# The gate row of the first output projection: multiplied into the projection's result instead of into its weights

## The chip, the cores and the metric

The kernel runs on one core of one Trainium2 chip. The metric is the device time of one execution in microseconds; less is better. TensorE (PE) does the matrix products into the PSUM banks PB0 to PB7, VectorE (DVE) and ScalarE (ACT) do the elementwise work, GpSimd (POOL) issues the gathers and a little elementwise work, and SyncE (SP) issues the weight loads.

## The reference

Two transformer-like blocks follow one another on 256 positions with 1024 features. What matters here lies in the first block, between its attention half and its expert layer:

```python
        mixed = (g_attn * y_attn + g_pool * y_pool) @ w_out[layer]
        x = x + gate1 * mixed

        h2 = rms_norm(x, g_norm2[layer]) * (1.0 + scale2) + shift2
        x = x + gate2 * peer_ffn(h2, w_peer_q[layer], peer_subkeys[layer], peer_u[layer], peer_v[layer])
```

`gate1` is a row of 1024 numbers, one for each output feature, worked out from the condition vector `c`. `peer_ffn` scores keys with `h2 @ w_peer_q`, picks 128 experts for each position, and gathers a row of `u` and a row of `v` for each.

## The kernel before, in words

Everything is float32. The 256 positions are two tiles of 128 (t = 0, 1), the 1024 features eight chunks of 128 (`DC` = 8). Weights stream through `ring`, four slots in SBUF. A piece of weights is a unit, and a slot is loaded again by SP as soon as PE has told `unit_done` for the unit in it (L420). `w_here` tells that a load has landed. Each engine has a program written out by hand, and runs it in that order; semaphores tie the engines together. A helper `tell` counts a semaphore up behind an instruction and has the same engine wait for it before its next one; `link` is `tell` on an engine's own semaphore.

The stage around the change:

- **Up-projections.** For each of the eight chunks `dc`, PE multiplies the attention and the pooled branch by their weights (L771). DVE multiplies the two results by their gates (L1451, L1452) and adds them into `mixT[:, dc]` (L1453).
- **Scaling of the weights.** After chunks 3, 5 and 7, DVE also multiplies a piece of `w_out` where it lies in the ring by the row `gate1`, which stands in `brow[:, 0]` (L1458): one piece after chunk 3, one after chunk 5, two after chunk 7. `wo_scaled` counts the pieces.
- **First output projection.** When all of `mixT` is there, PE multiplies it by `w_out` (L792), tile 0 first, then tile 1; each has 16 products of 128 positions by 512 columns, four with each piece. The trace shows two records for each, 64 in all. For tile 0 it waits before each piece (L788).
- **Residual and norm of a tile** (`wo_residual`, `wo_root`, `h2_row`). DVE adds the two halves of the result, out of PSUM, to `X` (L1493); ACT squares and sums the row (L2140 for tile 0, L2145 for tile 1); DVE and ACT work out the reciprocal root (L1500, L2142 or L2147, L1129 to L1132); DVE scales, weights and shifts the row into `XN` (L1506, L1508); PE transposes it (L780). Tile 0's transposes stand on PE between the second and the third piece of tile 1's projection. ACT and DVE copy the transposed tile to `hT` (L2130, L1513).
- **Query projection and routing.** PE multiplies `hT` by `w_peer_q` (L839; for the first head of tile 0 alone earlier, L808) and the queries by the keys (L826). DVE picks the experts (L1526 to L1568). POOL waits for `route_ready` and gathers, for each position, 128 pairs of rows (L2401). The first gathers of all also wait until buffers that the query projection uses are free. For each gathered pair DVE takes a dot product (L1579), ACT a GELU (L2183), DVE builds a diagonal matrix (L1590), and PE adds the weighted row (L856).

Between the scaling and the first residual DVE also works out sixteen small numbers for the second block (`s5_coefs`, L1292 to L1306). Behind the gathers come four feed-forward layers, a state-space layer and an attention layer; the change doesn't touch them.

Of the kernel before, what the change touches and what calls it, by code (L numbers as in the profile page):

```python
# [16 lines left out]
ALU = mybir.AluOpType  # L17
# [3 lines left out]
P = 128  # L21
D = 1024
# [33 lines left out]
NS = 4  # L56
# [37 lines left out]
UNIT = {(name, i): u for u, (name, i, _) in enumerate(PLAN)}  # L94
# [34 lines left out]
def build(nc, a, out):  # L129
    ctx = ExitStack()  # L130
    with ctx:
        def sb(name, shape, dt=F32):
            return ctx.enter_context(nc.sbuf_tensor(name, shape, dt))

        def sem(name):
            return ctx.enter_context(nc.semaphore(name))


        ring = sb("ring", [P, NS, SLOT])
        X = sb("X", [P, TT, D])  # L140
        XN = sb("XN", [P, TT, D])
# [37 lines left out]
        def part(at, *shape):  # L179
            n = int(np.prod(shape))  # L180
            v = arena[:, at:at + n]
            if len(shape) == 2:
                v = v.rearrange("p (a b) -> p a b", b=shape[1])
            if len(shape) == 3:
                v = v.rearrange("p (a b c) -> p a b c", b=shape[1], c=shape[2])
            return v


        brow = part(0, 4, D)
# [123 lines left out]
        PB = [ctx.enter_context(nc.psum_tensor(f"PB{b}", [P, 512], F32)) for b in range(8)]  # L313
# [10 lines left out]
        w_here = [sem(f"w_here{s}") for s in range(NS)]  # L324
# [6 lines left out]
        var_ready, root_ready, rstd_ready = sem("var_ready"), sem("root_ready"), sem("rstd_ready")  # L331
        r_full, r_kept, gate_scaled = sem("r_full"), sem("r_kept"), sem("gate_scaled")
        sq_act, dg_ready, h2_ready = sem("sq_act"), sem("dg_ready"), sem("h2_ready")
        t0_full, wo_scaled = sem("t0_full"), sem("wo_scaled")
        sq0_act, var0_ready, root0_ready = sem("sq0_act"), sem("var0_ready"), sem("root0_ready")
        h1_act, h1_dve = sem("h1_act"), sem("h1_dve")
        q0_full, q0_done, sc0_full, sc0_done = sem("q0_full"), sem("q0_done"), sem("sc0_full"), sem("sc0_done")
# [12 lines left out]
        x_done = sem("x_done")  # L350
# [145 lines left out]
        def _(pe):  # L496
# [147 lines left out]
            for i in range(2):  # L644
                u = UNIT[("nat", i)]
# [116 lines left out]
            for i in range(4):  # L762
                u = UNIT[("up", i)]
                here(u)
                for c in range(2):
                    dc = 2 * i + c
# [8 lines left out]
            def h2_transposes(t):  # L775

                pe.wait_ge(h2_ready, t + 1)
                for r in range(2):
                    for j in range(4):
                        mm = pe.transpose(PB[H2_BANK[t] + r][:, j * P:(j + 1) * P],  # L780
                                          XN[:, t, (4 * r + j) * P:(4 * r + j + 1) * P], ident[:, :])
                    mm.then_inc(tr_full, 1)

            for t in range(TT):
                for i in range(4):
                    u = UNIT[("wo", i)]
                    if t == 0:
                        pe.wait_ge(wo_scaled, i + 1)  # L788
                    for k in (2 * i, 2 * i + 1):
                        for n in range(2):  # L790
                            o = (k - 2 * i) * D + n * 512
                            mm = pe.matmul(PB[2 + 2 * t + n][:, :], lhsT=mixT[:, k, t * P:(t + 1) * P],  # L792
                                           rhs=ring[:, u % NS, o:o + 512], start=(k == 0), stop=(k == DC - 1))
                    if t:
                        mm.then_inc(unit_done, 1)
                        if i == 1:
                            h2_transposes(0)
                if t == 0:
                    mm.then_inc(t0_full, 1)
# [30 lines left out]
            for i in range(4):  # L830
                u = UNIT[("pq", i)]
# [154 lines left out]
            for i in range(16):  # L986
# [5 lines left out]
                if i == 15:  # L992
                    u = UNIT[("glu", 0)]
# [116 lines left out]
        def _(dve):  # L1110
            v = nc.vector
            count = Count()

            def tell(ins, s):

                ins.then_inc(s, 1)
                dve.wait_ge(s, count.up(s))
# [6 lines left out]
            def link(ins):  # L1124
                tell(ins, dve_link)
# [257 lines left out]
            def keep_rows():  # L1383

                at = 0
                for n in range(1, ROWS_A + 1):
                    _, lo, hi = BROW[n - 1]
                    dve.wait_ge(brow_full, n)
                    tell(v.tensor_copy(flat[:, at:at + hi - lo], PB[6 + n % 2][:, 0:hi - lo]), brow_dve)
                    at += hi - lo  # L1390
# [54 lines left out]
            for dc in range(DC):  # L1445
                i, c = dc // 2, dc % 2
                if c == 0:
                    dve.wait_ge(half_done, HALVES[("up", i)] + 1)
                else:
                    dve.wait_ge(unit_done, UNIT[("up", i)] + 1)  # L1450
                link(v.tensor_tensor(tmp[:, 0, 0:T], PB[c][:, 0:T], sg[:, dc, :], ALU.mult))  # L1451
                link(v.tensor_tensor(tmp[:, 1, 0:T], PB[c][:, T:2 * T], sg[:, DC + dc, :], ALU.mult))  # L1452
                tell(v.tensor_tensor(mixT[:, dc, :], tmp[:, 0, 0:T], tmp[:, 1, 0:T], ALU.add), mixT_done)  # L1453
                for i in ((), (0,), (1,), (2, 3))[dc // 2] if dc % 2 else ():
                    u = UNIT[("wo", i)]
                    dve.wait_ge(w_here[u % NS], 16 * (u // NS + 1))
                    wv = ring[:, u % NS, 0:2 * D].rearrange("p (a b) -> p a b", b=D)
                    tell(v.tensor_tensor(wv, wv, brow[:, 0, :].unsqueeze(1).broadcast_to([P, 2, D]), ALU.mult), wo_scaled)  # L1458

            s5_coefs()  # L1460

# [23 lines left out]
            def wo_residual(t):  # L1485

                if t == 0:
                    dve.wait_ge(t0_full, 1)
                else:
                    dve.wait_ge(unit_done, UNIT[("wo", 3)] + 1)  # L1490
                for n in range(2):
                    xs = X[:, t, n * 512:(n + 1) * 512]
                    tell(v.tensor_tensor(xs, PB[2 + 2 * t + n][:, :], xs, ALU.add), x_done)  # L1493

            def wo_root(t, squared, var_told, rooted, done):

# [13 lines left out]
            def keep_h2(t):  # L1510
# [3 lines left out]
                                   PB[H2_BANK[t] + 1][:, :].rearrange("p (j q) -> p j q", j=4)), h1_dve)  # L1514

            wo_residual(0)
            wo_root(0, (sq0_act, 1), var0_ready, (root0_ready, 1), dve_link)
            h2_row(0)
            keep_h2(0)
            wo_residual(1)  # L1520
            wo_root(1, (sq_act, 2), var_ready, (root_ready, 2), rstd_ready)
            h2_row(1)
# [462 lines left out]
        def _(act):  # L1985
# [125 lines left out]
            exps(0, 1, L1, T, HD ** -0.5)  # L2111
            flat = brow.rearrange("p a b -> p (a b)")
            at = sum(hi - lo for _, lo, hi in BROW[:ROWS_A])
            for n in range(ROWS_A + 1, len(BROW) + 1):
                _, lo, hi = BROW[n - 1]
                act.wait_ge(brow_full, n)
                tell(s.copy(flat[:, at:at + hi - lo], PB[6 + n % 2][:, 0:hi - lo]), brow_act)
                at += hi - lo
# [234 lines left out]
        def _(pool):  # L2353
# [61 lines left out]
            def carry(lo, hi):  # L2415
                _, mag, _, _, _, a0, a1, a2, _, _, cos, sin, a3, _, wr, wi = (s5p[:, k, lo:hi] for k in range(16))
                g.tensor_tensor(a0, wr, cos, ALU.mult)
                g.tensor_tensor(a1, wi, sin, ALU.mult)
                g.tensor_tensor(a2, wr, sin, ALU.mult)
                link(g.tensor_tensor(a3, wi, cos, ALU.mult))  # L2420
                g.tensor_tensor(wr, a0, a1, ALU.subtract)
                link(g.tensor_tensor(wi, a2, a3, ALU.add))
                g.tensor_tensor(wr, wr, mag, ALU.mult)
                tell(g.tensor_tensor(wi, wi, mag, ALU.mult), decay_ready)
# [122 lines left out]
def program(nc, arrays):  # L2547
    args = {n: nc.dram_tensor(f"in_{n}", x.shape, mybir.dt.from_np(x.dtype), kind="ExternalInput").ap()
            for n, x in arrays.items()}
    out = nc.dram_tensor("out_0", (T, D), F32, kind="ExternalOutput").ap()  # L2550
    build(nc, args, out)
# [11 lines left out]
```

## Time and profile before

| | |
|---|---|
| median of 3 runs | 2001.56 us |
| lowest and highest run | 1995.31 and 2004.07 us |
| span of the profiled execution | 1997.5 us |
| share of the span that PE, DVE, ACT, POOL are busy | 89%, 72%, 29%, 20% |
| the gathers, from first issue to the last dot product's end | about 250 to 904 us |

The times shown do not say which execution was profiled, so its own time beside the span is not known; the median of the runs lies 4.06 us above the span. A share of the whole span is an average over stages of quite different kinds. For a change in one stage, the chain of waits in that stage says more: it names at each step the instruction that released the next.

### The profile page before, as it was taken

What the parts mean: (1) busy time and instruction counts of PE and PEld (TensorE: products, weight loads), DVE (VectorE), ACT (ScalarE), POOL (GpSimd) and SP (SyncE); (2) the same over time, 40 slices, a digit from 0 to 9 for tenths busy, and PEclk for the clock granted to TensorE, in tenths of its full rate; (3) what the DMA queues carried; (4) which work ended last, traced back from release to release, by engine and by line L of the source; (5) the groups of instructions that cost most, each with busy time, mean ns of one, the idle gap of its engine ahead of it and who ended that gap; (6) DMA issues with size and microseconds to landing.
All of it is one profiled execution on the core that took longest, in us unless ns stands there. A gap on an engine that the chain in (4) does not pass through costs nothing.

```text
span 1997.5 us, 24316 instructions
## 1 busy us (share of the span) xinstructions
PE 1782.3 (89%) x9244; PEld 1332.3 (67%) x9244; DVE 1432.2 (72%) x2695; ACT 581.8 (29%) x753; POOL 406.2 (20%) x368
## 2 busy tenths in 40 slices
PE   5989897777787778789999898999999999989999
PEld 3768563333333333337889777899989997779998
DVE  7875588888888888867777698465566556867555
ACT  1232120010000110004444310354545444456442
POOL 0020055544444445430000178000000000000000
PEclk9999899988988989899999999999999999999999
DMA  9843399999999999994544431545554553534553
GB/s 394 342 155 108 118 405 421 421 422 421 421 421 421 418 420 414 412 378 162 187 174 173 147 106 65 179 159 188 185 195 158 189 188 137 177 118 159 189 189 116
DMA packets 63851, 502.09 MB, mean 251 GB/s; under 512 B 7200, under 2 KB 7456, under 8 KB 11296
## 3 DMA queue, kind: packets, MB, share of 16 engines
q0 software_dynamic: 37008, 268.98, 32.5%
q1 hardware_dynamic: 25776, 229.40, 31.5%
q10 hardware_dynamic: 992, 2.74, 0.3%
q8 instruction: 43, 0.70, 0.1%
q14 instruction: 32, 0.26, 0.0%
HBM read 500.04 MB, written 1.05 MB: 251 GB/s over the span
## 4 chain that ended last, share of the span: by engine, by line
PE 58%; DVE 18%; DMA 15%; issue 4%; ACT 3%; POOL 1%; SPq 0%; DVEq 0%; ACTq 0%; POOLq 0%
PE PB L874 20%; PE PB L885 9%; PE PB L856 8%; DMA arena<-in_uv,eidx 8%; DMA ring<-in_uv,eidx 7%; PE PB L665 3%; DVE arena L1579 2%; PE PB L554 2%; PE PB L601 2%; PE PB L1014 2%; ACT gu_hi L2205 1%; PE PB L839 1%; PE PB L771 1%; PE PB L792 1%; PE PB L962 1%
## 5 line engine op out<-in xcount | busy, mean ns | idle before, releaser
L856 PE MATMUL PB<-arena 128*128 128x512 f32 x604 | 306.3, 666 | 91.5 <-DVE arena L1590 91.5
L874 PE MATMUL PB<-h_hi,gu_hi 128*128 128x256 f32 x1344 | 378.6, 282 | 5.0 <-DVE gu_lo L1630 5.0
L874 PE MATMUL PB<-h_hi,gu_lo 128*128 128x256 f32 x1344 | 377.5, 281 | 0.0
L874 PE MATMUL PB<-h_lo,gu_hi 128*128 128x256 f32 x1344 | 376.4, 280 | 0.0
L1630 DVE TENSOR_TENSOR gu_lo<-ring,gu_hi 128x2048 fp32r<-128x2048 f32 x85 | 194.9, 2293 | 158.4 <-ACT gu_hi L2205 158.1
L856 PEld LDWEIGHTS PB<-arena 128*128 128x128 f32 x604 | 125.1, 213 | 272.0 <-issue 149.1
L2401 POOL DMA_INDIRECT arena<-in_uv,eidx x193 | 222.5, 1153 | 336.4 <-PE PB L856 207.1
L1579 DVE CUSTOM_DVE_ANT_0 arena<-arena,XN 128x1024 f32<-128x1024 f32 x187 | 223.2, 1222 | 67.9 <-DMA arena<-in_uv,eidx 67.8
L874 PEld LDWEIGHTS PB<-h_hi,gu_hi 128*128 128x128 f32 x1344 | 254.3, 189 | 12.6 <-DVE gu_lo L1630 9.8
L874 PEld LDWEIGHTS PB<-h_lo,gu_hi 128*128 128x128 f32 x1344 | 252.2, 188 | 2.7
L874 PEld LDWEIGHTS PB<-h_hi,gu_lo 128*128 128x128 f32 x1344 | 253.3, 188 | 0.0
L2205 ACT CAST gu_hi<-ring 128x2048 fp32r<-128x2048 f32 x84 | 160.4, 1910 | 151.9 <-DVE a_lo L1652 151.8
L2183 ACT ACTIVATE gl<-dots 128x4 f32<-128x4 f32 x62 | 12.7, 205 | 438.5 <-DVE dots L1579 438.4
L885 PE MATMUL PB<-dn_hi,a_hi 128*128 128x512 f32 x352 | 138.9, 395 | 0.1
L885 PE MATMUL PB<-dn_lo,a_hi 128*128 128x512 f32 x352 | 138.3, 393 | 0.0
L885 PE MATMUL PB<-dn_hi,a_lo 128*128 128x512 f32 x352 | 137.4, 390 | 0.0
L856 PE MATMUL PB<-ring,act_gs 128*128 128x512 f32 x168 | 87.5, 670 | 39.6 <-DVE act_gs L1590 39.6
L1635 DVE TENSOR_TENSOR dn_lo<-ring,dn_hi 128x1024 fp32r<-128x1024 f32 x88 | 107.0, 1215 | 0.0
L1640 DVE TENSOR_TENSOR act_gs<-PB,XN 128x256 f32<-128x256 f32 x88 | 37.3, 424 | 94.4 <-PE PB L874 93.1
L2213 ACT ACTIVATE act_gs<-act_gs 128x256 f32<-128x256 f32 x88 | 36.9, 420 | 233.5 <-DVE act_gs L1640 233.5
L2401 POOL DMA_INDIRECT ring<-in_uv,eidx x63 | 80.6, 1279 | 93.3 <-PE PB L856 83.1
L856 PEld LDWEIGHTS PB<-ring,act_gs 128*128 128x128 f32 x168 | 34.0, 210 | 91.7 <-DVE act_gs L1590 54.1
(407 smaller groups left out, 2967.7 us busy)
## 6 DMA issues: line engine op xcount, KB each, us to landing
ring<-in_ffn SPq DMA_DIRECT2D x88, 1536.0 KB, 6.5
arena<-in_ada SPq DMA_DIRECT2D x23, 768.0 KB, 9.7
ring<-in_qkv SPq DMA_DIRECT2D x12, 1024.0 KB, 4.8
ring<-in_zg SPq DMA_DIRECT2D x8, 1024.0 KB, 6.0
ring<-in_s5b SPq DMA_DIRECT2D x8, 1024.0 KB, 4.8
ring<-in_ada SPq DMA_DIRECT2D x4, 1536.0 KB, 14.0
ring<-in_up SPq DMA_DIRECT2D x4, 1024.0 KB, 4.8
ring<-in_wo SPq DMA_DIRECT2D x4, 1024.0 KB, 4.9
```

The lines of the kernel that those rows point to most:

```text
L554: mm = pe.matmul(PB[c][:, 0:T], lhsT=w_chunk(u, c, k), rhs=src[:, k, :], start=(k == 0), stop=(k == DC - 1))
L601: mm = pe.matmul(PB[2 + 2 * t + n][:, :], lhsT=h[:, k, t * P:(t + 1) * P], rhs=w[:, w_part % 2, o:o + 512], start=(k == 0 and m == 0), sto ...
L665: mm = pe.matmul(PB[c][:, 0:T], lhsT=w_chunk(u, c, k), rhs=hT[:, k, :], start=(k == 0), stop=(k == DC - 1))
L856: mm = pe.matmul(PB[2 + 2 * t + h][:, :], lhsT=diag(n), rhs=uv[n % UVB][:, 1, h * 512:(h + 1) * 512], start=False, stop=False, skip_group_ ...
L874: mm = pe.matmul(PB[j % 2][:, b * T:(b + 1) * T], lhsT=w[:, j % 2, o:o + P], rhs=h[:, k, :], start=(k == 0 and m == 0), stop=(k == DC - 1 ...
L885: mm = pe.matmul(PB[2 + 2 * t + h][:, :], lhsT=x[:, j % 2, t * P:(t + 1) * P], rhs=w[:, j % 2, h * 512:(h + 1) * 512], start=False, stop=( ...
L1014: mm = pe.matmul(PB[2 + 2 * (m % 2) + t][:, :], lhsT=h[:, k, t * P:(t + 1) * P], rhs=w[:, w_part % 2, (k % 4) * 512:(k % 4 + 1) * 512], st ...
L1579: v.tensor_tensor_reduce(out=u[:, 0, :], in0=u[:, 0, :], in1=XN[:, t, :], scale=1.0, scalar=0.0, op0=ALU.mult, op1=ALU.add, accum_out=dots ...
L1630: v.tensor_tensor(gu_lo[:, j % 2, :], ring[:, (u0 + j) % NS, 0:2 * D], gu_hi[:, j % 2, :].bitcast(F32), ALU.subtract).then_inc(gu_lo_done, 1)
L1635: v.tensor_tensor(dn_lo[:, j % 2, :], ring[:, (u0 + j) % NS, 2 * D:3 * D], dn_hi[:, j % 2, :].bitcast(F32), ALU.subtract).then_inc(dn_lo_d ...
L2205: s.copy(gu_hi[:, j % 2, :], ring[:, u % NS, 0:2 * D]).then_inc(gu_hi_done, 1)
L2401: g.indirect_dma_start(uv[j].rearrange("p a d -> p (a d)"), None, a["uv"], bass.IndirectOffsetOnAxis(ap=eidx[:, t, h * PK + i:h * PK + i + 1],
```

## The change

The four multiplications of `w_out` in the ring by the gate row are taken out of the up-projection loop. PE now waits for the landing of each piece where it waited for its scaling. The residual of each tile, which added the projection's result to `X` in one instruction per half, now multiplies the result by the gate row into `XN` (not in use there at that time) and then adds `XN` to `X`. Lines behind L1453 have moved up by four or five in the changed kernel.

```diff
@@ PE, first output projection
                     if t == 0:
-                        pe.wait_ge(wo_scaled, i + 1)
+                        here(u)
@@ DVE, behind the up-projections
                 tell(v.tensor_tensor(mixT[:, dc, :], tmp[:, 0, 0:T], tmp[:, 1, 0:T], ALU.add), mixT_done)
-                for i in ((), (0,), (1,), (2, 3))[dc // 2] if dc % 2 else ():
-                    u = UNIT[("wo", i)]
-                    dve.wait_ge(w_here[u % NS], 16 * (u // NS + 1))
-                    wv = ring[:, u % NS, 0:2 * D].rearrange("p (a b) -> p a b", b=D)
-                    tell(v.tensor_tensor(wv, wv, brow[:, 0, :].unsqueeze(1).broadcast_to([P, 2, D]), ALU.mult), wo_scaled)
@@ DVE, wo_residual
                 for n in range(2):
-                    xs = X[:, t, n * 512:(n + 1) * 512]
-                    tell(v.tensor_tensor(xs, PB[2 + 2 * t + n][:, :], xs, ALU.add), x_done)
+                    cs = slice(n * 512, (n + 1) * 512)
+                    link(v.tensor_tensor(XN[:, t, cs], PB[2 + 2 * t + n][:, :], brow[:, 0, cs], ALU.mult))
+                    tell(v.tensor_tensor(X[:, t, cs], X[:, t, cs], XN[:, t, cs], ALU.add), x_done)
```

On PE the order stays; here are the first products of the output projection, tile 0, and what each waits for (`w_here1` is the landing of a load in ring slot 1):

```order
-L792 MATMUL PB<-ring,arena 128x512 [waits wo_scaled,mixT_done]
+L792 MATMUL PB<-ring,arena 128x512 [waits w_here1,mixT_done]
 L792 MATMUL PB<-ring,arena 128x512 x3
-L792 MATMUL PB<-ring,arena 128x512 [waits wo_scaled]
+L792 MATMUL PB<-ring,arena 128x512 [waits w_here2]
```

The wait for DVE's scaling became a wait for the load; the wait for `mixT` in front of the first product is still there.

On DVE, this is the residual of tile 0 and the start of its norm (`t0_full` is told by the last product of tile 0):

```order
-L1493 TENSOR_TENSOR X<-PB,X 128x512 [waits t0_full,s5p_ready]
-L1493 TENSOR_TENSOR X<-PB,X 128x512 [waits x_done]
-L1500 TENSOR_SCALAR stat<-stat 128x1 [waits sq0_act,x_done]
+L1488 TENSOR_TENSOR XN<-PB,arena 128x512 [waits t0_full,s5p_ready]
+L1489 TENSOR_TENSOR X<-X,XN 128x512 [waits dve_link]
+L1488 TENSOR_TENSOR XN<-PB,arena 128x512 [waits x_done]
+L1489 TENSOR_TENSOR X<-X,XN 128x512 [waits dve_link]
+L1496 TENSOR_SCALAR stat<-stat 128x1 [waits sq0_act,x_done]
```

Two instructions became four, each waiting for the one before, all of them ahead of the norm; tile 1 has the same.

## Rows read from the trace of the kernel before

**Rows 1.** The page: the span, and the busy time of PE and DVE.
```profile
span 1997.5 us, 24316 instructions
PE 1782.3 (89%) x9244; PEld 1332.3 (67%) x9244; DVE 1432.2 (72%) x2695; ACT 581.8 (29%) x753; POOL 406.2 (20%) x368
```

**Rows 2.** Chain of waits, 195 to 330 us: start, length, what held the end.
```profile
198.61 0.43 DVE arena L1451
...
199.53 0.43 DVE arena L1453
...
200.01 20.87 PE PB L792 x48
220.88 1.03 PE PB L780 x8
221.90 6.88 PE PB L792 x16
...
228.88 0.70 DVE X L1493
...
230.39 1.16 ACT XN L2145 x2
...
238.44 7.80 PE PB L839 x32
...
272.05 1.74 PE PB L826 x8
```

**Rows 3.** DVE, 186 to 204 us, in order of time; in brackets idle time before, releaser.
```profile
186.18 2.29 DVE L1458 TENSOR_TENSOR ring<-ring,arena 128x2048 f32<-128x2048 f32 x1
...
198.61 0.42 DVE L1451 TENSOR_TENSOR arena<-PB,arena 128x256 f32<-128x256 f32 x1 [1.86 <-PE PB L771]
...
203.36 2.29 DVE L1458 TENSOR_TENSOR ring<-ring,arena 128x2048 f32<-128x2048 f32 x1 [1.08 <-DMA ring<-in_wo]
```

**Rows 4.** The same view, 214 to 222 us: tile 0's residual, norm, transposes.
```profile
214.12 1.42 DVE L1493 TENSOR_TENSOR X<-PB,X 128x512 f32<-128x512 f32 x2 [4.89 <-PE PB L792]
...
217.47 11.66 SPq L420 DMA_DIRECT2D ring<-in_pq  x4
...
219.53 1.22 DVE L1508 TENSOR_TENSOR XN<-XN,arena 128x1024 f32<-128x1024 f32 x1
219.85 0.19 PEld L792 LDWEIGHTS PB<-ring,arena 128*128 128x128 f32 x1 [0.24 <-issue]
220.81 0.86 PEld L780 LDWEIGHTS PB<-ident,XN 128*128 128x128 f32 x8 [0.76 <-DVE XN L1508]
```

**Rows 5.** DVE, 906 to 909 us: the expert layer's residual of tile 1.
```profile
906.05 0.69 DVE L1465 TENSOR_TENSOR arena<-PB,arena 128x512 f32<-128x512 f32 x1 [2.06 <-PE PB L856]
906.77 0.69 DVE L1466 TENSOR_TENSOR X<-X,arena 128x512 f32<-128x512 f32 x1
...
908.95 2.29 DVE L1630 TENSOR_TENSOR gu_lo<-ring,gu_hi 128x2048 fp32r<-128x2048 f32 x1
```

**Rows 6.** POOL, first gather, in order of time.
```profile
250.36 1.20 POOL L2401 DMA_INDIRECT arena<-in_uv,eidx  x1 [100.12 <-DVE eidx L1564]
```

**Rows 7.** Busy by stretch: us, PE, PEld, DVE, ACT, POOL (records), granted clock, DMA, GB/s.
```profile
198.50:200.00 1.50, 0.01 (x1) 0.00 (x0) 1.28 (x4) 0.00 (x0) 0.00 (x0) 1.00 0.62 87
200.00:220.00 20.00, 19.99 (x47) 9.01 (x48) 11.57 (x26) 1.35 (x3) 0.00 (x0) 1.00 0.18 65
230.50:232.50 2.00, 0.06 (x1) 0.00 (x0) 0.43 (x3) 1.51 (x4) 0.00 (x0) 1.00 0.90 377
...
235.50:238.40 2.90, 1.97 (x8) 1.57 (x8) 0.73 (x3) 0.58 (x1) 0.00 (x0) 0.50 0.00 0
238.40:243.20 4.80, 4.75 (x19) 4.59 (x20) 4.35 (x20) 0.27 (x1) 0.00 (x0) 0.50 0.00 0
...
246.20:273.80 27.60, 27.52 (x128) 23.97 (x127) 20.56 (x71) 8.20 (x17) 10.54 (x10) 1.00 0.94 365
...
250.00:904.00 654.00, 522.89 (x1133) 227.64 (x1132) 532.59 (x1405) 62.03 (x128) 303.10 (x256) 0.92 1.00 412
```

More of the change, by code:

```diff
@@ L333, in build @@
         sq_act, dg_ready, h2_ready = sem("sq_act"), sem("dg_ready"), sem("h2_ready")
-        t0_full, wo_scaled = sem("t0_full"), sem("wo_scaled")
+        t0_full = sem("t0_full")
         sq0_act, var0_ready, root0_ready = sem("sq0_act"), sem("var0_ready"), sem("root0_ready")
```

## The prediction

> **What bounds the kernel now.** The page says that PE is busy 89% of the span and DVE 72% [rows 1]. From these shares one would guess that taking work off DVE brings little, but they say nothing of a single stage. So I went to the chain of waits, in the stretch around the change [rows 2]. Read it downwards: DVE finishes the last chunk of the mixed branch (L1453, ending at 199.96), PE starts the output projection 0.05 us later and runs 48 of its 64 records without a break, transposes tile 0's normalized row at 220.88, and runs the last 16 records, to 228.78. Then DVE's residual of tile 1 (L1493), the norm, and the query projection (L839, from 238.44) follow one behind the other, up to the last key product at 273.79. None of the four scalings (L1458) is in this chain; both residual instructions of tile 1 are.
>
> Next I looked at what stands around the scalings, in order of time [rows 3]. They take 2.29 us each, four of them. The reader is to see the brackets: behind the third scaling's chunk, DVE still sat idle 1.86 us waiting for PE before the last chunk's first multiplication at 198.61, and the last scaling waited 1.08 us for its weights to land at 203.36. Then I looked at tile 0's residual [rows 4]: DVE had been idle 4.89 us before it. Its row became ready at 220.75 (219.53 + 1.22), and PE's next weight load came at 220.81, while its matmuls in flight ended at 220.88 [rows 2].
>
> **What is removed.** Four multiplications of 2.29 us [rows 3], 9.17 us of DVE work. What lies beside them: the first two end before the next chunk's products need them, the last two run while PE already multiplies. The start of the output projection hangs on the last chunk of `mixT`, which DVE does when PE delivers it (the 1.86 us of idle time), with or without the scaling. The removed wait in front of each piece is replaced by one for the load, whose last lands at 203.36. PE reaches the fourth piece after 24 records. At the pace of 48 records in 20.87 us [rows 2], 0.435 each, this is at 200.01 + 10.4 = 210.4 us. The scaling was done at 205.65 and the load is there at 203.36, so both are early, and PE neither starts nor runs sooner. The small numbers for the second block (L1292 to L1306) move ahead by some 2 us and end in what was already idle time. I cost the whole removal at nothing. If that cover were gone, it would be a gain of at most 2.29 us, one scaling ahead of the projection's start.
>
> **What is added.** Per tile, the two instructions of the residual become four in a row. The same four, on the same shapes, stand in the expert layer's residual [rows 5]: a multiplication out of PSUM and an addition, 0.69 us each, twice. From the first start at 906.05 to the next instruction at 908.95 they take 2.90 us, 0.725 each with the semaphore between them. The old pair runs at the same pace, 0.70 and a few hundredths of issue each [rows 2], so 1.45 us. The addition is thus 1.45 us for each tile.
>
> - Tile 0. DVE has no work that waits behind it but the norm. The row is ready at 222.20 instead of 220.75. In the kernel before, PE's transposes were released with 0.1 us or less to spare: the row's end and PE's arrival stand at 220.81 and 220.88 [rows 2, 4]. So all of it is seen: PE sits idle about 1.45 us before tile 0's transposes, and the last 16 records of tile 1's projection come 1.45 us later.
> - Tile 1. It starts 1.45 us later and takes 1.45 us more, and it is in the chain [rows 2]. ACT's squares, the root, the scaled row, the transposes and the query projection follow 2.90 us later.
>
> **Who waits for that.** On SP, the loads of the query weights wait for ring slots. All four pieces are issued by 229.13 (217.47 + 11.66) [rows 4]; two of them come 1.45 us later, for products that start at 238.44 and run past 260, so that stays hidden. On POOL, nothing stands before the first gather; it waits 100.12 us for DVE's indices [rows 6]. DVE starts the routing right behind the copy of tile 1, so the first gather comes at about 253.3. Later first-round gathers wait for PE's query products, also 2.90 us later. From there the transfers run at 412 GB/s with the DMA engines busy at 1.00 up to 904 us [rows 7]: there is no slack in which a late start is made good. What follows the gathers waits for their end.
>
> **The sum.** 0 for the removal, 2 x 1.45 = +2.90 us for the residuals. On the profiled span of 1997.5 us that makes 2000.4. The shown times do not say which execution was profiled, so I put the same 2.90 us on the median of 2001.56, which lies 4.06 above the span: **2004.5 us**, +0.14%.
>
> Here the Trainium skill would give another price. In "VectorE: DVE Perf Modes", the section on the TRN2 errata, a table puts an instruction at 58 cycles plus one for each element from SBUF and at 120 plus one out of PSUM, at 0.96 GHz; for 512 elements I estimate 0.594 and 0.658 us from it, and the added time would be 2 x (2 x (0.594 + 0.658) - 2 x 0.658) = 2.38 us before issue gaps, instead of 2.76. The rows show 0.69 us for both [rows 5], so the table's difference between the two sources is not seen here and the sum goes by the rows.
>
> **The rivals.**
>
> *The low clock lasts longer (slower than before).* PE is idle around tile 1's norm, and its granted clock, 1.00 at 230.50 to 232.50, is 0.50 (the lower level of 1.2 GHz) at 235.50 to 243.20, and 1.00 again from 246.20 on [rows 7]. The query projection begins in the low part. The change lengthens the time in which PE does little by 1.45 us, and adds a gap of 1.45 us before tile 0's transposes. If the clock then stays low through the query and key products, the 27.60 us from 246.20 to 273.80, which are PE's and in the chain, would take up to as much again: 2004.5 + 27.6 = 2032 us. It decides from the point at which over 7.1 us are lost, which is 14 us more at the low level; then it is slower by more than 0.5%. Against it: a gap of 1.50 us before the projection (198.50 to 200.00) left the clock at 1.00 in the next 20 us [rows 7], and in the kernel before the clock was back 7.8 us after the query projection began, at the latest.
>
> *The low clock is shorter.* If the rise comes no later although the work comes 2.90 us later, less of it runs slowly. At most, the 1.97 us of transposes and 4.75 us of products at 0.50 would halve [rows 7], 3.4 us back: 2001.1 us. In "TensorE: Matmul & The Clock Gate", Part 1, the Trainium skill says that the number of matmuls run slowly after a start differs between runs of the same kernel, which would allow either of these two; no two runs stand side by side here.
>
> *Half of it is hidden.* If PE's break before tile 0's transposes is not real (ends of matmuls are modelled), tile 0's 1.45 us could lie beside products still in flight: 2003.0 us. Against it, the weight load of these transposes waited 0.76 us for DVE [rows 4].
>
> *The scaling was in the way after all.* Then up to 2.29 us come back, 2002.2 us. Against it, DVE's idle time before the last chunk [rows 3].
>
> **How the numbers follow.** Forecast (+2.90) 0.68; low clock shorter 0.10; half hidden 0.07; scaling in the way 0.04; low clock longer 0.08, of which 0.05 reaches past 0.5%; a fall of over 0.5% that no row gives, 0.03. About 0.5%, 10 us, is what a measurement of this kernel can tell from no change. So: faster 0.03; same 0.68 + 0.10 + 0.07 + 0.04 + 0.03 = 0.92; slower 0.05. For the range, the single runs lay 6.25 below and 2.51 above their median, and I allow a new median half of each. The low end is the case of the shorter low clock, 2001.1 less 3.1, 1998; the high end is the forecast plus 1.3, plus 3.2 for a low clock that lasts some 6 us longer, 2009.
>
> **What would show it right or wrong.** In the profile of the changed kernel there should be no multiplication of ring by row in the up-projection, and the output projection should still start about 200.0. Tile 0's residual should take 2.9 us instead of 1.42, and a gap of about 1.4 us should open on PE before tile 0's transposes, released by DVE. The last product of tile 1 should end near 230.2, the query projection should start near 241.3, the first gather near 253.3, the last gather's work near 907. Should PE start the projection earlier than 199.5, the removal was worth something after all. Should the gap before tile 0's transposes be missing, half the sum falls. Should the first gather come 2.9 us late but the expert layer end on time, the gathers had slack. A time outside of 1998 to 2009 would mean that the clock or the gathers did something that this chain does not hold.

## The result, and the profile after

| | before | changed |
|---|---|---|
| median | 2000.78 us | 2004.13 us |
| lowest to highest of 20 runs each | 1995.31 to 2004.07 | 2002.61 to 2006.11 |
| span of the profiled execution | 1997.5 us | 2000.9 us |

The ratio is 1.0016, 95% interval 1.0009 to 1.0022: the changed kernel is slower by 3.3 us, between 1.8 and 4.4. The forecast was +2.90 us, and 2004.5 us on a median of 2001.56 that three runs had given; over 20 runs that median is 2000.78. The profiled execution of the changed kernel took 2002.67 us, 1.8 more than its span.

The page of the changed kernel shows VectorE with 7.2 us less work than before [rows 1], and a longer span:

```profile
span 2000.9 us, 24312 instructions
PE 1782.0 (89%) x9244; PEld 1333.4 (67%) x9244; DVE 1425.0 (71%) x2695; ACT 581.8 (29%) x753; POOL 402.1 (20%) x368
```

The chain of waits in the same stretch as [rows 2] (start, length, what held the end; lines behind the removed scaling have moved up):

```profile
200.03 14.02 PE PB L792 x32
214.14 0.70 DVE XN L1488
...
222.29 1.09 PE PB L780 x8
223.38 6.88 PE PB L792 x16
230.36 0.70 DVE XN L1488
231.08 0.70 DVE X L1489
231.81 0.70 DVE XN L1488
232.53 0.70 DVE X L1489
233.32 1.16 ACT XN L2141 x2
...
238.50 1.97 PE PB L780 x8
...
241.37 8.24 PE PB L839 x32
...
275.42 1.74 PE PB L826 x8
```

Hold it against [rows 2]. The projection starts at the same time, 200.03 against 200.01. There its first entry ran through 48 records, up to tile 0's transposes. Now it ends after the 32 of tile 0, and VectorE's new instruction (XN, L1488) enters the chain there: tile 0's residual and norm have become what PE waits for. Tile 1's residual is four entries of 0.70 us where two stood.

The instructions in order of time (in brackets idle time before, and who ended it) show the new gap, and where VectorE's freed time went:

```profile
200.01 0.21 DVE L1292 TENSOR_TENSOR s5p<-s5p,base_lo 128x32 f32<-128x32 f32 x1
...
214.14 0.69 DVE L1488 TENSOR_TENSOR XN<-PB,arena 128x512 f32<-128x512 f32 x1 [10.58 <-PE PB L792]
...
222.28 0.85 PEld L780 LDWEIGHTS PB<-ident,XN 128*128 128x128 f32 x8 [2.21 <-DVE XN L1504]
222.29 1.09 PE L780 MATMUL PB<-ident,XN 128*128 128x128 f32 x8 [1.39 <-DVE XN L1504]
...
253.29 1.20 POOL L2397 DMA_INDIRECT arena<-in_uv,eidx  x1 [103.36 <-DVE eidx L1560]
```

VectorE's idle time ahead of the first residual grew from 4.89 us [rows 4] to 10.58. The 5.7 us between are the last two scalings and the wait for a load between them (2 x 2.29 + 1.08, [rows 3]); they are now simply waited through. PE had no idle time ahead of tile 0's transposes and now has 1.39 us. The first gather is issued at 253.29, 2.93 later than [rows 6].

### The profile page after: what moved, and what is told of

Its sections match the earlier page's. It is cut to its first block, busy times and chain, and to the rows that moved or that the text cites. A ratio compares the mean times of both kernels' runs of the same rounds, so it can differ in the third digit from the quotient of the medians.

```text
span 2000.9 us, 24312 instructions
## 1 busy us (share of the span) xinstructions
PE 1782.0 (89%) x9244; PEld 1333.4 (67%) x9244; DVE 1425.0 (71%) x2695; ACT 581.8 (29%) x753; POOL 402.1 (20%) x368
## 3 DMA queue, kind: packets, MB, share of 16 engines
q10 hardware_dynamic: 992, 2.74, 0.4%
HBM read 500.04 MB, written 1.05 MB: 250 GB/s over the span
## 4 chain that ended last, share of the span: by engine, by line
PE 58%; DVE 18%; DMA 15%; issue 4%; ACT 3%; POOL 1%; SPq 0%; DVEq 0%; ACTq 0%; POOLq 0%
PE PB L874 20%; PE PB L885 9%; PE PB L856 9%; DMA arena<-in_uv,eidx 8%; DMA ring<-in_uv,eidx 6%; PE PB L665 3%; DVE arena L1575 2%; PE PB L554 2%; PE PB L601 2%; PE PB L1014 2%; PE PB L839 1%; ACT gu_hi L2201 1%; PE PB L771 1%; PE PB L792 1%; DVE gu_lo L1197 1%
## 5 line engine op out<-in xcount | busy, mean ns | idle before, releaser
L2205 ACT CAST dn_hi<-ring 128x1024 fp32r<-128x1024 f32 x88 | 92.3, 1049 | 5.9 <-PE PB L885 5.6
```

The lines of the kernel that those rows point to most:

```text
L2205: s.copy(dn_hi[:, j % 2, :], ring[:, (u0 + j) % NS, 2 * D:3 * D]).then_inc(dn_hi_done, 1)
```

## The experiments

Times come with the ratio to runs of the kernel before on the same chip, five rounds each. 0.001 is 2 us, and an interval of such a ratio is about 0.002 wide, so a median alone cannot tell 1.4 from 2.9 us. The trace can. Executions differ in when they reach the output projection: from 200.0 to 204.0 us over the fourteen profiles here, with no edit ahead of it except the removed or replaced scaling. Each profile is therefore read from the projection's first record. The table is taken from the traces of all kernels; the last column is the time from the first gather's issue to the expert layer's residual of tile 1.

| kernel | projection's start | to the first gather | to the key products' end | first gather to residual |
|---|---|---|---|---|
| before | 200.01 | 50.35 | 73.78 | 655.69 |
| changed | 200.03 | 53.26 | 77.13 | 657.55 |
| removal alone | 201.36 | 50.35 | 73.94 | 654.37 |
| addition alone | 203.60 | 53.26 | 76.07 | 654.45 |
| tile 0 only | 200.73 | 51.79 | 74.49 | 654.38 |
| tile 1 only | 202.73 | 51.80 | 74.61 | 654.74 |
| halves of tile 1, before | 204.04 | 49.61 | 72.57 | 655.37 |
| halves of both, changed | 200.04 | 50.33 | 73.84 | 655.20 |
| PE kept busy, changed | 203.75 | 56.41 | 77.55 | 654.80 |
| halves and busy, before | 200.15 | 50.93 | 72.07 | 655.36 |
| halves and busy, fewer products | 200.88 | 48.74 | 69.87 | 656.61 |
| busy, fewer products, changed | 203.64 | 52.37 | 73.51 | 655.05 |
| addition, scaling by ones | 203.64 | 53.24 | 76.05 | 654.03 |
| changed, again | 202.69 | 53.25 | 77.10 | 654.87 |

### Removal alone

The changed kernel with the old residual:

```diff
-                    cs = slice(n * 512, (n + 1) * 512)
-                    link(v.tensor_tensor(XN[:, t, cs], PB[2 + 2 * t + n][:, :], brow[:, 0, cs], ALU.mult))
-                    tell(v.tensor_tensor(X[:, t, cs], X[:, t, cs], XN[:, t, cs], ALU.add), x_done)
+                    xs = X[:, t, n * 512:(n + 1) * 512]
+                    tell(v.tensor_tensor(xs, PB[2 + 2 * t + n][:, :], xs, ALU.add), x_done)
```

> The changed kernel with the old residual: the scaling is gone and nothing takes its place, so the gate row is left out of the computation. Theory (the scaling lay wholly beside PE's work, the change costs what the longer residuals cost): 0 against the kernel before, within 1 us; the output projection starts at 200.0, tile 1's last product ends near 228.8, first gather near 250.4. Rival (the scaling was in the way, and its removal gave something back that the residuals then cost twice): 1 to 2.3 us faster.

Measured: 0.9996 (0.9987 to 1.0005), and 50.35 us from the projection's start to the first gather, to the hundredth that of the kernel before. This count begins with the projection and could not see the projection start earlier, which is where the prediction put the 2.29 us that might come back. So the trace has to be read from the first record of the up-projections (L771), which stands ahead of the removed scaling. In the kernel before, then with the removal alone:

```profile
170.64 27.88 PE PB L771 x128
200.01 20.87 PE PB L792 x48
```

```profile
171.99 27.88 PE PB L771 x128
201.36 20.87 PE PB L792 x48
```

It is 29.37 us to the projection in both, and 29.36 or 29.37 in all fourteen profiles. Taking 9.17 us of work off VectorE moved neither the projection's start nor what follows up to the first gather; the rival falls. The interval of the time alone, -2.6 to +1.0 us, would not have ruled it out.

### Addition alone

The kernel before, scaling kept, with the new residual:

```diff
-                    xs = X[:, t, n * 512:(n + 1) * 512]
-                    tell(v.tensor_tensor(xs, PB[2 + 2 * t + n][:, :], xs, ALU.add), x_done)
+                    cs = slice(n * 512, (n + 1) * 512)
+                    link(v.tensor_tensor(XN[:, t, cs], PB[2 + 2 * t + n][:, :], brow[:, 0, cs], ALU.mult))
+                    tell(v.tensor_tensor(X[:, t, cs], X[:, t, cs], XN[:, t, cs], ALU.add), x_done)
```

> The kernel before, scaling kept, with the four-instruction residual of the changed kernel, so the gate row is multiplied in twice. Theory: +2.9 us against the kernel before, the same as the whole change (+3.3 measured), first gather near 253.3. Rival (the scaling was in the way): slower than the whole change by 1 to 2.3 us, +4.3 to +5.6.

Measured: 1.0007 (0.9998 to 1.0016), 53.26 us to the first gather, again the value of the whole change. The stage behaves as the theory says. The median of +1.4 us was less than expected; the last pair of runs below takes that up.

### Tile 0 alone, tile 1 alone

The changed kernel, with the old residual for the other tile (`t == 1` for the second run):

```diff
-                    link(v.tensor_tensor(XN[:, t, cs], PB[2 + 2 * t + n][:, :], brow[:, 0, cs], ALU.mult))
-                    tell(v.tensor_tensor(X[:, t, cs], X[:, t, cs], XN[:, t, cs], ALU.add), x_done)
+                    if t == 0:
+                        link(v.tensor_tensor(XN[:, t, cs], PB[2 + 2 * t + n][:, :], brow[:, 0, cs], ALU.mult))
+                        tell(v.tensor_tensor(X[:, t, cs], X[:, t, cs], XN[:, t, cs], ALU.add), x_done)
+                    else:
+                        tell(v.tensor_tensor(X[:, t, cs], PB[2 + 2 * t + n][:, :], X[:, t, cs], ALU.add), x_done)
```

> The changed kernel with the old two-instruction residual for tile 1, so tile 1 goes without the gate row. Theory (tile 0 had no slack on PE): +1.4 us, a gap of about 1.4 us on PE ahead of tile 0's transposes, tile 1's last product near 230.2, first gather near 251.8. Rival (tile 0's part is hidden beside products in flight): 0, first gather near 250.4.

> The changed kernel with the old two-instruction residual for tile 0, so tile 0 goes without the gate row. Theory: +1.4 us, no gap ahead of tile 0's transposes, first gather near 251.8. Rival (tile 0 hidden, tile 1 carries it all): +2.9 to +3.3. If tile 0 alone and tile 1 alone add to less than the whole change, the clock took the rest: the query projection's first 32 records took 8.24 us after the change and 7.80 before.

Measured: 1.0004 (0.9995 to 1.0013) and 1.0006 (0.9997 to 1.0015). To the first gather 51.79 and 51.80 us: +1.44 and +1.45, together 2.89 of the 2.91 that the whole change costs there. In order of time, tile 0 alone:

```profile
200.73 20.87 PE L792 MATMUL PB<-ring,arena 128*128 128x512 f32 x48 [1.50 <-DVE arena L1453]
222.98 1.09 PE L780 MATMUL PB<-ident,XN 128*128 128x128 f32 x8 [1.39 <-DVE XN L1507]
...
252.52 1.20 POOL L2400 DMA_INDIRECT arena<-in_uv,eidx  x1 [101.50 <-DVE eidx L1563]
```

and tile 1 alone:

```profile
202.73 20.87 PE L792 MATMUL PB<-ring,arena 128*128 128x512 f32 x48 [1.50 <-DVE arena L1453]
223.53 1.09 PE L780 MATMUL PB<-ident,XN 128*128 128x128 f32 x8
...
254.53 1.20 POOL L2400 DMA_INDIRECT arena<-in_uv,eidx  x1 [101.77 <-DVE eidx L1563]
```

The bracket behind tile 0's transposes is there with tile 0's longer residual and gone without it: 1.39 us of idle PE, with at most 0.1 us of slack used up before it. The rival that half would be hidden falls, by the stage; the intervals of the two times reach from -1 to +3 us and cannot tell.

### Column halves

If what counts is how much of the residual lies behind PE's last product, an order in which half of it can be done earlier should give it back. PE works off one 512-column half with all of `w_out`, then the other. In the kernel before, for tile 1:

```diff
-                for i in range(4):
-                    for k in (2 * i, 2 * i + 1):
-                        for n in range(2):
+            for n in range(2):
+                for k in range(DC):
...
+                if n == 0:
+                    mm.then_inc(t0_full, 1)
+                    h2_transposes(0)
```

VectorE waits for the first half by `t0_full`, for the second by `unit_done` as before. In the changed kernel the same was done for both tiles.

> The kernel before, with tile 1's projection done column half by column half, so that DVE adds the first half while PE works on the second. Only one of the two additions is then left behind PE. Theory (each residual instruction of tile 1 behind PE's last product costs its 0.72 us in the chain): from the projection's start to the first gather 49.6 us instead of 50.35, and 0.7 us faster. Rival (PE's later release of the ring slots delays the query weights, whose loads come up to 5 us later): the first head's early products wait for their load; the first gather not earlier than before.

> The changed kernel with the projections of both tiles done column half by column half, and the residual of a half as soon as it is there. Theory: of the four residual instructions only two are left behind PE's last product in each tile, as in the kernel before; from the projection's start to the first gather 50.35 us again instead of 53.26, the time that of the kernel before, 0 within 1 us. Rival (the multiplication and addition slow PE or each other in some other way): it stays 1.5 to 2.9 us behind.

Measured, in the kernel before: 0.9990 (0.9981 to 0.9999), 49.61 us to the first gather, 0.74 less. In the changed kernel: 0.9995 (0.9986 to 1.0004), 50.33 us, 2.93 less than the changed kernel itself, back at the value of the kernel before. In both the rival falls, and in the second the cost of the change is hidden without taking any of its work away.

### Keeping PE busy during the norm

The granted clock is low in the query projection [rows 7]. In the changed kernel, the windows around it (us, PE, PEld, DVE, ACT, POOL busy, granted clock, DMA share, GB/s):

```profile
221.00:222.30 1.30, 0.01 (x1) 0.01 (x1) 1.23 (x1) 0.00 (x0) 0.00 (x0) 1.00 1.02 277
222.30:230.00 7.70, 7.70 (x24) 3.96 (x25) 0.69 (x1) 0.58 (x1) 0.00 (x0) 1.00 0.56 211
...
238.40:241.30 2.90, 1.97 (x8) 1.57 (x8) 0.74 (x2) 0.58 (x1) 0.00 (x0) 0.50 0.00 0
...
246.50:247.00 0.50, 0.50 (x2) 0.37 (x2) 0.47 (x3) 0.00 (x0) 0.00 (x0) 0.50 0.00 0
247.00:249.00 2.00, 2.00 (x10) 1.72 (x9) 1.80 (x7) 0.00 (x0) 0.00 (x0) 0.98 0.00 0
```

The new gap left the clock at 1.00, and the low stretch ends 3.8 us later than 243.20, which is 0.9 more than the 2.9 by which the work moved. At half the clock 0.9 us more cost an estimated 0.45, and the first 32 records of the query projection took 8.24 us instead of 7.80 [rows 2]. To price it, products that nobody reads were put into PE's idle time, `m` = 7 and 5 in the changed kernel, 2 and 5 in the kernel before with tile 1's halves:

```diff
+            def keep_busy(m):
+                for _ in range(m):
+                    pe.matmul(PB[1][:, :], lhsT=ident[:, :], rhs=brow[:, 1, 0:512], start=True, stop=True)
...
                 mm.then_inc(q0_full, 1)
+                keep_busy(7)
...
             early_head()
+            keep_busy(5)
             h2_transposes(1)
```

> The changed kernel, with twelve products of 128 by 512 whose results nobody reads, seven behind the first head's early products and five behind its key product, so that PE is not idle during tile 1's residual and norm. Theory (the granted clock falls because PE idles there, and its low stretch costs tile 1's transposes 0.9 us and the query projection's first 32 records 1.7 to 2.8 us): the clock stays 1.00 up to the gathers, the first 32 records take 5.4 us instead of 8.24, the first gather comes 52.4 us after the projection's start, the end of the key products 2.6 to 3.7 us earlier than after the change, and the time is within 1 us of the kernel before. Rival (the products do not hold the clock, or they delay the transposes): +3 us or more against the kernel before.

> The kernel before with tile 1's column halves and seven products whose results nobody reads (two and five) in PE's idle time. Theory: 0.7 us from the halves, 0.9 us from the transposes at the full clock, 1.7 to 2.4 us from the query projection: 3.3 to 4.0 us faster than the kernel before. Rival (the gathers are bound by the transfers from the first one on, and only the first gather's time counts): 1.6 us faster.

Measured: 1.0024 (1.0015 to 1.0033) and 1.0001 (0.9992 to 1.0010), both missed what the theory expected; in the first the rival's second half came about, that the products delay the transposes. The sizing was at fault: each of these products is two records, 0.87 us and not 0.43, so the seven ran 6.17 us and the five 4.46, beyond the idle time. In the changed kernel they delayed first the key product and then tile 1's transposes, and the first gather came at 56.41 instead of 53.26. The clock did stay at 1.00 and the first 32 records of the query projection took 5.49 us. With fewer products, 1 and 2 in the kernel before with halves, 3 and 2 in the changed kernel:

> The kernel before with tile 1's column halves, and one unread product behind the first head's early products and two behind its key product: half as many as in the run before, where each turned out to be two records and 0.87 us long, so that they held up tile 1's transposes. Theory: the clock stays 1.00, the first 32 records of the query projection take 5.5 us, and tile 1's transposes start when its row is ready; from the projection's start to the end of the key products 70 us instead of 73.8; 3 to 4 us faster than the kernel before. Rival (three short products do not hold the clock): 0.7 us faster, as with the halves alone.

> The changed kernel with three unread products behind the first head's early products and two behind its key product, 2.6 and 1.7 us of PE's idle 3.4 and 2.4 us. Theory: the clock stays 1.00; the first gather comes 52.4 us after the projection's start, the key products end 73.6 us after it instead of 77.1; the time is within 1 us of the kernel before, so the low clock costs about as much as the whole change. Rival (the clock falls all the same, or its low stretch is not in the way): +2.9 us against the kernel before.

Measured: 0.9990 (0.9981 to 0.9998) and 1.0006 (0.9998 to 1.0015). Now the products fit, and tile 1's transposes run at the full clock (1.09 us instead of 1.97): the first gather comes 0.87 us earlier than with the halves alone, and 0.89 earlier than in the changed kernel. This is what the low clock costs on the way to the first gather. The chain, of the first of the two:

```profile
237.71 5.49 PE PB L849 x32
...
269.01 1.74 PE PB L836 x8
```

The key products end 69.87 us after the projection's start (269.01 + 1.74 less 200.88), 3.9 earlier than in the kernel before. But the time is that of the halves alone, 0.9990 both, where 3 to 4 us were expected. The window of the transfers suggests why. In that kernel, then in the kernel before (us, PE busy, granted clock, DMA share, GB/s):

```profile
250.00:262.00 12.00, 12.00 (x58) 1.00 0.87 337
262.00:276.00 14.00, 11.76 (x48) 0.96 1.01 424
```

```profile
250.00:262.00 12.00, 12.00 (x58) 1.00 0.92 346
262.00:276.00 14.00, 12.24 (x57) 1.00 1.01 422
```

As soon as the first seven gathers are under way, the DMA engines are nearly full, and full from 262 on in both. In all fourteen profiles their share is 1.00 or more in every stretch that was read from 10 to 640 us after the first gather. Key products that end earlier let no more through, while a first gather that comes earlier starts the stream earlier. In the table, too, the time from the first gather to the residual stays within 654.0 to 657.6 for all fourteen, though the key products end from 21.1 to 23.9 us after that gather. So the rival of the second run, that only the first gather's time counts, fits better than the theory. The times do not decide it. By that rival the first of the two should be 1.6 us faster and the second 2.0 us slower; by the theory 3 to 4 us faster, and the same within 1 us. The intervals, 0.4 to 3.8 us faster and from 0.4 us faster to 3.0 slower, leave room for both.

### The addition with the result kept, beside the change

`Removal alone`, `addition alone` and the two single tiles gave somewhat smaller times than 0, +2.9 and +1.4, and all four had a first gather to residual of 654.4 to 654.7 us. They compute other rows and so pick other experts. To see whether that was the reason, the kernel before got the new residual as in `addition alone`, and the scaling was kept as work, but by ones:

```diff
-                    wv = ring[:, u % NS, 0:2 * D].rearrange("p (a b) -> p a b", b=D)
-                    tell(v.tensor_tensor(wv, wv, brow[:, 0, :].unsqueeze(1).broadcast_to([P, 2, D]), ALU.mult), wo_scaled)
+                    wv = ring[:, u % NS, 0:2 * D].rearrange("p (a b) -> p a b", b=P)
+                    tell(v.tensor_tensor(wv, wv, ones[:, :].unsqueeze(1).broadcast_to([P, 2 * DC, P]), ALU.mult), wo_scaled)
...
```

> The kernel before with the four-instruction residual, and with the scaling kept as work but by ones in place of the gate row, so that the result and the experts picked are those of the kernel before. Theory (the scaling costs nothing, the residuals cost 2.9 us; the runs that left the gate out or put it in twice picked other experts, whose gathers took about 1.2 us less from the first gather to the residual behind them, 654.4 to 654.7 us against 654.8 to 657.6 in the others): from the projection's start to the first gather 53.26 us, from there to the residual 655 us or more, and +2.9 us against the kernel before, the same as the whole change beside it. Rival (the addition alone really costs 1.4 us): +1.4 us, and 1.5 us less than the whole change.

> The changed kernel once more, on the chip of the run beside it. Theory: +2.9 us, 53.26 us from the projection's start to the first gather, and the same time as the addition with ones within 1 us. Rival (the removal of the scaling costs something that its trace does not show): 1.5 to 2 us slower than the addition with ones.

Measured: 1.0010 (1.0000 to 1.0019) and 1.0011 (1.0002 to 1.0020), medians 2003.48 and 2003.49 us. With the scaling or without it, the time is the same within the intervals of some 2 us, and in the trace the first gather comes after 53.24 and 53.25 us: the four multiplications cost nothing there, and the residuals cost all. One thing differs: the key products end 1.05 us later in the changed kernel (77.10 against 76.05), and so they did in the first pair (77.13 against 76.07), because the query projection's first 32 records took 8.24 and 8.21 us in the two profiles of the changed kernel and 7.18 and 7.17 in the two of the addition. The cause was not tried, and with two profiles of each it can be chance; in the times, 2003.49 against 2003.48 us, nothing of it is seen. The guess on the experts falls: with the experts of the kernel before, the gathers of the addition took 654.03 us, the least of all. That time scatters by itself, by 3.6 us over the fourteen profiles.

## Why the prediction was right

- **What bounds the stage.** The chain of waits was the right view: PE's start, its gap and VectorE's residual stand after the change where the steps had put them, within 0.1 us (tile 1's last product 230.26 against 230.2, first gather 253.29 against 253.3).
- **The removal at nothing.** Shown twice: alone it left the way to the projection at 29.37 us and from there to the first gather at 50.35, and the addition took 53.24 to 53.26 with the scaling as without it.
- **The addition at 1.45 us a tile.** Tile 0 alone cost 1.44, tile 1 alone 1.45, both together 2.91. The rows of the same four instructions in another stage [rows 5] gave the right price, and the assumption that tile 0 had no slack on PE held.
- **No slack in the gathers.** The late start was not made good. The changed kernel's profile shows the expert layer's residual 4.79 us later, not 2.90; 1.86 of that is the scatter of the gather time (657.55 against 655.69), of which nothing points at the change: run again, it took 654.87. Behind that residual 1.4 us came back (1090.06 us from it to the end of the span against 1091.45, and 1090.1 to 1095.0 over the fourteen). That the two profiled spans lie 3.4 us apart, so near the forecast, is thus partly luck; the medians of 20 runs each are not.
- **The sum.** +2.90 forecast, +3.3 measured (1.8 to 4.4), and in the second comparison 0.0011, 2.2 us (0.4 to 4.0). In the absolute figure two errors partly cancelled: the median that the forecast started from was 0.8 us high, and the step 0.4 us short. The low clock moved with the work and 0.9 us beyond it; the first 32 records of the query projection took 8.24 us against 7.80, and from 7.06 to 8.24 over all the profiles that left PE idle. Neither of the two rivals on the clock came about at the size that the prediction gave it.
- **One reading was off.** The prediction followed the chain through the query and key products to the gathers and let them share in the delay. In the kernel before with tile 1's halves and fewer unread products these products ended 3.9 us earlier, and the measured gain, 2.0 us (0.4 to 3.8), is near the first gather's 1.6. That the path over VectorE's routing to the first gather alone sets the time fits the full DMA engines; the times themselves leave it open. For this change both moved together, so the sum was not touched.

## What to carry to other kernels

Work on an engine is worth what it costs where it stands: four long multiplications in the shade of another engine's work were free, and two short ones behind the last product of a tile cost their full length twice. Before moving an operation from weights to results because it is smaller there, look at which side of the last product it lands on. Where it must stand behind, let the products finish one column half before the other, and half of it is hidden again. In a kernel whose runs scatter by more than the effect, measure the stage from a fixed instruction in the trace; a stage's time there repeated to 0.02 us while the medians moved by 2. Take that instruction from ahead of every edit: counted from the projection, an earlier projection would have been missed.

## What the runs showed of the hardware that was not expected

- An unread product of 128 by 512 in float32 is two records, 0.87 us in all: six records in 2.74 us, four in 1.88. Three and two such products in idle stretches of 3.4 and 2.4 us went with a granted clock of 1.00 throughout, where without them it fell to 0.50, and the query projection's first 32 records then took 5.49 us instead of 7.06 to 8.24. One and two such products did the same in the kernel before with tile 1's halves.
- Two executions of the changed kernel reached the projection at 200.03 and 202.69 us. Most of it is one group early on, the 64 records of L651. The chain in the first and then in the second execution:

```profile
39.93 19.28 PE PB L651 x64
```

```profile
40.44 21.46 PE PB L651 x64
```

The granted clock from 30 to 42 us, where PE is still partly idle, was 0.86 in the first and 0.69 in the second, and from 42 to 62 us 1.00 and 0.93. The same program thus differed by 2.7 us before the change's stage was reached, nearly as much as the change is worth. What decides when the clock rises there was not tried.
